# Norm statistics of a two-block transformer kernel turned to tokens on partitions

**Profile.** How to read it: one execution, slowest core, us unless ns; L and a number is a source line. 1 busy time by engine, 2 the same in 40 slices (tenths; PEclk the granted TensorE clock), 3 DMA queues, 4 the chain that set the end, 5 groups by cost and what they waited for, 6 DMA issues and landing times.

```text
span 2802.4 us, 42816 instructions
## 1 busy us (share of the span) xinstructions
PE 2721.5 (97%) x18410; PEld 2499.1 (89%) x18418; DVE 2108.0 (75%) x2088; ACT 1693.9 (60%) x1856; POOL 71.8 (3%) x114
## 2 busy tenths in 40 slices
PE   7999999999999999999999999999999999999998
PEld 6999999999999989989999999888888888888886
DVE  5777647876667658767577667688898989888896
ACT  4555536654555546645577654677777777677675
POOL 1100000001000000000000000000000000000000
PEclk9999999999999999999999989999999999999999
DMA  7545447745536457634588733698988989898894
GB/s 237 170 147 166 154 159 257 268 141 170 157 121 196 151 181 268 229 96 136 187 296 299 256 93 106 244 371 339 379 340 339 377 344 372 335 382 338 340 373 182
DMA packets 304403, 679.22 MB, mean 242 GB/s; under 512 B 16560, under 2 KB 238032, under 8 KB 261072
## 3 DMA queue, kind: packets, MB, share of 16 engines
q1 hardware_dynamic: 288832, 617.67, 61.5%
q0 software_dynamic: 15376, 58.75, 6.4%
HBM read 675.32 MB, written 4.69 MB: 243 GB/s over the span
## 4 chain that ended last, share of the span: by engine, by line
PE 79%; DVE 10%; ACT 8%; issue 2%; DMA 1%; SPq 0%; ACTq 0%; DVEq 0%
PE bank L550 75%; DVE ew_lo L1871 4%; ACT ring_tail L2058 3%; ACT w_hi L1989 2%; DVE ring_low L1362 1%; PE bank L1166 1%; DMA ring_head<-in_w_in 1%; PE bank L630 1%; DVE std L1295 1%; PE bank L590 1%; DVE ring_tail L1319 0%; DVE ring_low L1282 0%; PE bank L669 0%; DVE xT L1616 0%; ACT ew_hi L2342 0%
## 5 line engine op out<-in xcount | busy, mean ns | idle before, releaser
L1871 DVE TENSOR_TENSOR ew_lo<-ring_head,ew_hi 128x2048 fp32r<-128x2048 f32 x336 | 759.3, 2287 | 41.5 <-ACT ew_hi L2342 41.5
L2342 ACT CAST ew_hi<-ring_head 128x2048 fp32r<-128x2048 f32 x336 | 640.6, 1915 | 223.9 <-PE bank L550 223.8
L550 PE MATMUL bank<-xs_hi,ring_low 128*128 128x256 f32 (+1 forms) x2608 | 511.9, 283 | 0.0
L550 PEld LDWEIGHTS bank<-xs_hi,ring_low 128*128 128x128 f32 (+1 forms) x2608 | 414.1, 190 | 1.5 <-issue 0.7
L550 PE MATMUL bank<-ew_hi,xe_hi 128*128 128x512 f32 x896 | 353.2, 394 | 0.0
L550 PE MATMUL bank<-ew_hi,xe_lo 128*128 128x512 f32 x896 | 349.3, 390 | 0.0
L550 PE MATMUL bank<-ew_lo,xe_hi 128*128 128x512 f32 x896 | 348.7, 389 | 0.0
L550 PE MATMUL bank<-x_hi,w_hi 128*128 128x256 f32 x1152 | 322.0, 287 | 13.5 <-ACT x_hi L2050 7.7
L550 PE MATMUL bank<-x_hi,ring_low 128*128 128x256 f32 x1152 | 316.6, 281 | 0.0
L1362 DVE TENSOR_TENSOR ring_low<-ring_head,w_hi 128x2048 fp32r<-128x2048 f32 x105 | 240.0, 2289 | 101.1 <-ACT w_hi L1989 101.1
L550 PE MATMUL bank<-x_lo,w_hi 128*128 128x256 f32 x1080 | 296.9, 281 | 0.0
(11 more groups left out here) (430 smaller groups left out, 5497.7 us busy)
## 6 DMA issues: line engine op xcount, KB each, us to landing
ring_head<-in_moe_w_gate SPq DMA_DIRECT2D x112, 1024.0 KB, 7.2
ring_head<-in_moe_w_up SPq DMA_DIRECT2D x112, 1024.0 KB, 7.0
ring_head<-in_moe_w_down SPq DMA_DIRECT2D x112, 1024.0 KB, 7.1
ring_head<-in_w_in SPq DMA_DIRECT2D x82, 1024.0 KB, 5.4
ring_tail<-in_ada_w POOLq DMA_DIRECT2D x48, 1024.0 KB, 10.0
ring_head<-in_ffn_w_in SPq DMA_DIRECT2D x44, 1024.0 KB, 6.4
ring_head<-in_ffn_w_out SPq DMA_DIRECT2D x22, 1024.0 KB, 8.7
ring_head<-in_xa_kv SPq DMA_DIRECT2D x16, 1024.0 KB, 5.4
```

Of the source, the lines that this page charges most:

```text
L550: ins = nc.tensor.matmul(out, lhsT, rhs, start=start, stop=stop, **kw)
L1871: v.tensor_tensor(ew_lo[:, h, :], ring(c % 6), ew_hi[:, h, :].bitcast(F32), ALU.subtract).then_inc(w_used[c % 6], 1)
L2342: a.copy(ew_hi[:, (e * len(PARTS) + c) % DEPTH_HI, :], ring(c % 6)).then_inc(f.count(part_hi), 1)
```

**Starting point.**

- Time, median of 3 runs: 2803.29 us (2802.19 to 2807.54)
- The profiled execution's own time: 2804.18 us
- Its span in the profile: 2802.4 us
- PE busy: 2721.5 us (97%)
- DVE busy: 2108.0 us (75%)
- ACT busy: 1693.9 us (60%)
- Mean granted clock of TensorE: 0.987
- Chain that ended last, by engine: PE 79%, DVE 10%, ACT 8%, issue 2%, DMA 1%
- Reciprocal of 128x256 (L1295, L1947): 12 times 1.75 us, 1% of the chain (L1295)
- Root of 128x256 (L2039, L2412): 12 times 0.47 us

**Computes.**

```python
def layer_norm(x, g, b):
    mu = jnp.mean(xf, axis=-1, keepdims=True)
    var = jnp.mean(jnp.square(xf - mu), axis=-1, keepdims=True)
    y = (xf - mu) * lax.rsqrt(var + LN_EPS)
    return (y * g + b).astype(x.dtype)

def rmsnorm(x, g):
    ...            # x / sqrt(mean(x * x) + eps) * g
```

**Modification.** The product is turned: each squared tile is now the stationary side, in two halves of 128 tokens, and one column of `ones` moves. The sums stand in two columns of the bank, tokens on partitions. Root and reciprocal work on 128x2. Then two products with the identity write the inverse, as 128x256, into the second half of a bank, from which DVE reads it while scaling. PE waits for the reciprocal in between, on `inv_ready`; DVE waits for the spread, on `inv_spread`. The idle products are split around the spreading.

```diff
+            def squares_summed(at, ts, first, final):
+                for t in ts:
+                    for j in range(2):
+                        mm(bank[at][:, j:j + 1], squares[:, t, j * P:(j + 1) * P], ones[:, 0:1], (t, j) == (first, 0), t == final,
+                           var_ready if (t, j) == (final, 1) else None, skip_group_check=True)
             def var_piece(q, at=4):
                 pe.wait_ge(squares_ready, f.next(squares_ready))
-                for t in (2 * q, 2 * q + 1):
-                    mm(bank[at][:, 0:TOK], ones[:, :], squares[:, t, :], t == 0, t == KD - 1, var_ready if t == KD - 1 else None)
+                squares_summed(at, (2 * q, 2 * q + 1), 0, KD - 1)
+            def inverse(at=4):
+                pe.wait_ge(inv_ready, f.next(inv_ready))
+                for j in range(2):
+                    mm(bank[at][:, TOK + j * P:TOK + (j + 1) * P], std[:, j:j + 1].to_broadcast([P, P]), ident, True, True,
+                       inv_spread if j else None)
...
-            def norm_var(at=4, idle=(5, 8), rest=None):
+            def norm_var(at=4, idle=(5, 5), rest=None, spread_at=4):
                 idle_products(idle[0])
                 for q in range(4):
                     var_piece(q, at)
                 if rest is not None:
                     rest()
-                idle_products(idle[1])
+                else:
+                    idle_products(2)
+                inverse(spread_at)
+                idle_products(idle[1], 7 if spread_at == 4 else at)
...
                     for q in range(4):
                         var_piece(q)
-                    three(2, 48, mem)
+                    def inverse_within(p, t, j):
+                        if (p, t, j) == (0, 4, 0):
+                            inverse()
+                    three(2, 48, mem, before=inverse_within)
                     three(3, 49, mem)
                     three_normed(0, 50)
...
-                    norm_var(idle=(0, 8), rest=lambda: modulation(2, folds[10:12], 12 * l, True))
+                    norm_var(idle=(0, 5), rest=lambda: modulation(2, folds[10:12], 12 * l, True))
...
-                    norm_var(0, (0, 8), lambda: modulation(3, range(33, 36), 24, True))
+                    norm_var(0, (0, 5), lambda: modulation(3, range(33, 36), 24, True), 7)
...
                 var_piece(3)
-                idle_products(8)
+                idle_products(2)
+                inverse()
+                idle_products(5)
...
-            def normed(src, gains, biases=None, halves=(x_hi, x_lo), covered=None):
+            def normed(src, gains, biases=None, halves=(x_hi, x_lo), covered=None, at=4):
                 hi, lo = halves
                 dve.wait_ge(std_ready, f.next(std_ready))
-                v.reciprocal(std[:, :], std[:, :]).then_inc(f.count(inv_ready), 1)
+                v.reciprocal(std[:, 0:2], std[:, 0:2]).then_inc(f.count(inv_ready), 1)
                 if covered is not None:
                     covered()
-                dve.wait_ge(inv_ready, f.now(inv_ready))
+                dve.wait_ge(inv_spread, f.next(inv_spread))
                 for k in range(KD):
-                    v.scalar_tensor_tensor(yT[:, k, :], src[:, k, :], gains[:, k:k + 1], std[:, :],
+                    v.scalar_tensor_tensor(yT[:, k, :], src[:, k, :], gains[:, k:k + 1], bank[at][:, TOK:2 * TOK],
                                            ALU.mult, ALU.mult).then_inc(f.count(scaled if k % 2 else vector_step), 1)
...
-                a.activation(std[:, :], bank[at][:, 0:TOK], ACT.Sqrt, bias=eps).then_inc(f.count(std_ready), 1)
+                a.activation(std[:, 0:2], bank[at][:, 0:2], ACT.Sqrt, bias=eps).then_inc(f.count(std_ready), 1)
```

More of the change, by code:

```diff
@@ L106 @@
     "fold_step": 0, "folded": 12, "gate_full0": 6, "gate_full1": 5, "gates_ready": 12, "heads_ready": 1,
-    "inv_ready": 3, "lam_dot": 1, "lam_exp": 1, "mean_ready": 3, "mixer_in": 2,
+    "inv_ready": 3, "inv_spread": 3, "lam_dot": 1, "lam_exp": 1, "mean_ready": 3, "mixer_in": 2,
     "mod_ready": 24, "mod_scaled": 24, "par_in": 16, "peak_ready": 20, "probs_ready": 20, "product_ready0": 6,
@@ L290, in program @@
         squares_ready, var_ready, std_ready = sem("squares_ready"), sem("var_ready"), sem("std_ready")
-        summed, added, inv_ready, scaled = (sem(n) for n in ("summed", "added", "inv_ready", "scaled"))
+        summed, added, inv_ready, inv_spread, scaled = (sem(n) for n in ("summed", "added", "inv_ready", "inv_spread", "scaled"))
         answer_ready = sem("answer_ready")
@@ L1244, in last_norm @@
                             pe.wait_ge(squares_ready, f.next(squares_ready))
-                            for t in (2 * q, 2 * q + 1):
-                                mm(bank[0][:, 0:TOK], ones[:, :], squares[:, t, :], t == 4, t == 3, var_ready if t == 3 else None)
+                            squares_summed(0, (2 * q, 2 * q + 1), 4, 3)
+                        inverse(0)
                     experts()
@@ L1638, in _ @@
                     rms_gain(0, 0)
-                normed(xT, gain, mods[:, l, 0:8], xs, late_gain if l else None)
+                normed(xT, gain, mods[:, l, 0:8], xs, late_gain if l else None, 7 if l else 4)
                 v.memset(att, 0.0).then_inc(f.count(vector_step), 1)
@@ L1946, in last_norm @@
                         dve.wait_ge(std_ready, f.next(std_ready))
-                        v.reciprocal(std[:, :], std[:, :]).then_inc(f.count(inv_ready), 1)
-                        dve.wait_ge(inv_ready, f.now(inv_ready))
+                        v.reciprocal(std[:, 0:2], std[:, 0:2]).then_inc(f.count(inv_ready), 1)
+                        dve.wait_ge(inv_spread, f.next(inv_spread))
                         for k in range(KD):
-                            v.scalar_tensor_tensor(yT[:, k, :], xT[:, k, :], eln[:, k:k + 1], std[:, :], ALU.mult,
+                            v.scalar_tensor_tensor(yT[:, k, :], xT[:, k, :], eln[:, k:k + 1], bank[0][:, TOK:2 * TOK], ALU.mult,
                                                    ALU.mult).then_inc(answer_ready if k % 2 else vector_step, 1)
@@ L2411, in last_norm @@
                         eng.wait_ge(var_ready, f.next(var_ready))
-                        a.activation(std[:, :], bank[0][:, 0:TOK], ACT.Sqrt, bias=eps2).then_inc(f.count(std_ready), 1)
+                        a.activation(std[:, 0:2], bank[0][:, 0:2], ACT.Sqrt, bias=eps2).then_inc(f.count(std_ready), 1)
                     experts(4)
```

**Predicted.** At each norm one chain, sums to scaling, was taken to set the order while TensorE had only idle products. Ten times 0.75 us, less 1.2 and 1, plus 1 made 6.3 us saved: 2797.0 us, range 2790.5 to 2802.

**Outcome.** The edit hardly moved the run time (+0.28%).

The changed kernel took 2813.12 us (median of 8 runs, 2811.34 to 2817.05), the kernel before 2804.45 us in the same comparison (8 runs, 2799.81 to 2808.26). The ratio is 1.0028, 95% interval 1.0018 to 1.0038. The medians differ by 8.7 us, where the change was forecast to save about 6 us.

What follows compares the result with a forecast made beforehand.

Steps and rivals of the forecast that it cites:

- freed DVE and ACT: Both engines, freed for 1.8 us a norm, may bring the next weights earlier, some 1 us in all.
- The mechanism: At an exposed norm, small root and reciprocal plus spreading take 1.3 to 1.7 us, not 2.26, saving 0.55 to 0.95.
- the last piece of the sums: Column sums at a norm's end: eight short passes replace four long ones, at 0.12 us each, staying near 0.9 us.
- Idle products ahead of the spreading: Two idle TensorE products before the spreading, 0.24 us each at full clock, are done before the reciprocal is.
- Modulation products ahead of the spreading: In three norms these products stand before the spreading and cost about 0.4 us of their gain.
- The covered norms: Two norms inside the cross attention, covered by products, where the change only adds about 0.5 us each.
- The way to slower: Short passes keep 0.12 us, spreading runs at low clock: exposed norms lose 0.3 us, covered 2.8, giving 2812; slower 0.06.

**Why the prediction was wrong.**

The change was forecast to save about 6 us, with 2797 us, since a root and a reciprocal of 128x256 on the path became a root and a reciprocal of 128x2 and two short spreading products. It took 2813.12 us instead of 2804.45.

**The main cause** is the granted clock of TensorE. With sums that move one column it fell from 2.4 to 1.2 GHz at ten of the twelve norms in the middle of the sums or at most 0.7 us behind their end, and the rest of the norm ran at half pace. At the other two, the first norm of the second block and the last, it fell within 1.5 us of the start of the sums in the kernel before and with 128 columns too, so there it needs no one-column sums. With 128 columns moved in place of one, and nothing else changed, it fell in this way at none of the ten, and the kernel took 2791.37 us: 22 us less, and 0.55% under the kernel before. The time at half clock, worked out from the mean granted clock and the span, was 73 us before, 135 us after and 50 us with 128 columns.

By the traces, over the ten norms whose end TensorE awaits:

| us, of one execution each | before | after | 128 columns |
|---|---|---|---|
| end of the last square to start of the root, summed | 22.8 | 33.7 | 23.8 |
| start of the root to the first scaling, summed | 23.6 | 21.7 | 13.5 |
| the two together against before | | +9.0 | -9.1 |
| span against before | | +12.8 | -12.8 |

The two norms inside the cross attention, which are covered by other products of TensorE, add 2.1 and 3.7 us in the changed kernel; with the +9.0 that makes 14.8 us, and 2.0 us of it came back at other places. With 128 columns they add 0.6 us each, and 4.8 us were gained elsewhere. The clock also fell less often there than before, but that this is the cause isn't shown, nor is the 1 us that freed DVE and ACT were to bring. Of the 10.9 us by which the first line grew, 3.5 us belong to the two norms at which the clock had fallen in the kernel before too.

**The mechanism was right, and so was its size, at the full clock.** Root to scaling was forecast to go from about 2.3 to between 1.3 and 1.7 us. With 128 columns it is 1.26 us in a plain norm, which saves 1.04 us where 0.55 to 0.95 had been forecast. In the changed kernel it is 1.78, because the idle products ahead of the spreading and the spreading ran at 1.2 GHz (its four passes 1.11 us, against 0.71).

**The step that failed was the last piece of the sums, which was said to stay near 0.9 us "either way".** The prediction took the pace of a one-column pass, 0.12 us, from the inner norms of the mixer, and the mean granted clock of that stretch, 0.64, for a condition under which it had been measured. The low clock was what followed: split in two, the stretch shows 1.00 during the one-column passes and 0.50 behind them. So 0.12 us was the pace at the full clock. After the fall it is 0.21 us, 1.7 us for the last eight passes. At the norm behind the second feed-forward the 32 passes took 6.42 us where 16 passes of 256 columns had taken 3.72, and the wait for the last sum went from 2.02 to 4.72 us.

**Idle products ahead of the spreading were said to end before the reciprocal does.** At the full clock they do: 0.59 us for the two, and the spreading began 0.05 us behind the reciprocal. At half clock they did not, and 0.88 us of them stood on the chain at the norm behind cross attention.

**Modulation products ahead of the spreading were said to cost 0.4 us of the gain in three norms.** In the changed kernel they turned it into a loss of 0.47, 0.47 and 0.81 us, from root to scaling: 1.85 us for eight of their passes at half clock, against 0.95 at the full clock with 128 columns in the sums, where the same norms gained 0.94 to 0.96 us, so that they cost 0.1 us of the gain.

**The covered norms were to add 0.5 us each.** At the full clock they do: 0.6 us each with 128 columns. In the changed kernel they added 2.1 and 3.7 us: TensorE had products there, but these ran at half pace, 17 passes in 3.3 us against 31.

**The way to slower that was named, 2812 us, was near the time, by another mechanism.** Its terms were short passes that keep 0.12 us at the full clock and a spreading at the low clock behind idle products, and both came true. But at 0.11 us the 32 short passes cost no more than 16 long ones at 0.22, as the kernel with 128 columns shows; what cost was that they brought the low clock about, which the way named as a circumstance. So its nearness to the time is in part luck: the exposed norms lost 0.9 us each on average where it had 0.3, and the covered ones 2.1 and 3.7 us where it had 2.8.

The Trainium skill, on the page "TensorE: Matmul & The Clock Gate", section "HAM oscillation — how this bites in real kernels", ties the fall of the clock to waits in which the engine is idle. The traces here differ: in the run with one column in the covered norms alone the clock fell with TensorE busy in the records for 8.00 of 8.00 us and no wait ahead of it. By the Trainium skill, page "TensorE: Matmul & The Clock Gate", section "Terms", the penalty is half the time at half clock. Between the changed kernel and the one with 128 columns, which differ in the columns alone, that would make an estimate of (135 - 50) / 2 = 42.5 us. The medians differ by 22 us: a part of the slow time cost nothing, like that of the five idle products behind the spreading, which ran for 2.34 us while DVE was scaling.

**What to carry to other kernels.**

A 32-bit product that moves one column past a stationary tile of its own was no cheaper here than one that moves 128 at the full clock (0.11 us a pass for both), and with runs of 32 such passes the clock fell for what followed: move the full width, and read one column of the result. Whether fewer columns than 128 would do was not measured. The inner norms of the mixer still move one column in all four kernels; in seven of their eight runs of 32 passes the clock fell during them or at most 0.6 us behind the start of the last, in the eighth 1.9 us behind it. Moving 128 columns there was not tried. When a price is read from another place of a trace, read the granted clock in pieces, during the operation and behind it, since a low mean may be what the operation does and not what it ran under. Busy time alone doesn't show this; a stretch in which TensorE is always busy and does half as many passes does.

**What was not expected of the hardware.**

- One-column passes at an always busy TensorE were followed by a granted clock of 0.50 at both covered norms (33 passes in 6.70 us against 61), and 128-column passes of the same number and pace were not, at either.
- 32-bit passes of 128 rows started 0.11 us apart at the full clock with 1 and with 128 columns moved, and 0.21 us apart with 1 at half clock; with 256 columns 0.22 us apart at the full clock.
- DVE scaled from PSUM as fast as from SBUF: eight in 3.22 us, against 3.26 us before.
